# First norm tile by tile with its key columns loaded apart, and expert gate and up matrices in 16384-byte runs

## What was changed

Three parts.

1. The first norm: each tile is squared, rooted (with scale and bias folded in), inverted and scaled on its own. The gain vector loads right after the first tile of x and before the constants. The 128 key columns of the first weight block load apart, ahead of the constant table, and the other 512 after it. TensorE transposes the four full tiles first, then makes the bias line, then runs the key group; the sample tile is transposed after that group.
2. Gate and up matrices: partition p holds rows 8p to 8p+7, one contiguous run of 16384 bytes, where it held rows 4p to 4p+3 of each half of the matrix, two runs of 8192. Down matrices stay.
3. The ffn norm writes its row in two halves of the new order, so that the same gather and transposes serve.

```diff
@@ class Norm
             def act(self, act, link):
-                ss, ms = SM[:, 0:NT], SM[:, 8:8 + NT]
+                nc.scalar.activation(SM[:, 17:18], SM[:, 18:19], ACT.Sqrt)
                 for t in range(NT):
                     self.wait_x(act, t)
                     r = rows(t)
-                    link(nc.scalar.activation(self.JUNK[0:r, :], X[0:r, t, :], ACT.Square, accum_out=ss[0:r, t:t + 1]))
-                nc.scalar.activation(SM[:, 16:17], part[:, 0:1], ACT.Square).then_inc(n_squares, 1)
-                act.wait_ge(n_means, self.at(1, 1))
-                nc.scalar.activation(SM[:, 24:24 + NT], ms, ACT.Sqrt).then_inc(n_roots, 1)
+                    nc.scalar.activation(self.JUNK[0:r, :], X[0:r, t, :], ACT.Square, accum_out=SM[0:r, t:t + 1])
+                    nc.scalar.activation(SM[:, 16:17], SM[:, 18:19], ACT.Square).then_inc(n_squares, 1)
+                    act.wait_ge(n_squares, t + 1)
+                    nc.scalar.activation(SM[0:r, 24 + t:25 + t], SM[0:r, t:t + 1], ACT.Sqrt, scale=1.0 / D, bias=SM[0:r, 200:201]).then_inc(n_roots, 1)
+                    if t >= 2:
+                        self.copies(act, t - 2)
+                self.copies(act, NT - 2)
+                self.copies(act, NT - 1)
             def dve(self, dve, link):
-                dve.wait_ge(n_squares, self.at(1, 1))
-                nc.vector.tensor_scalar(ms, ss, 1.0 / D, EPS, ALU.mult, ALU.add).then_inc(n_means, 1)
-                dve.wait_ge(n_roots, self.at(1, 1))
-                link(nc.vector.reciprocal(rr, rt))
                 for t in range(NT):
+                    r = rows(t)
+                    dve.wait_ge(n_roots, t + 1)
+                    link(nc.vector.reciprocal(SM[0:r, 32 + t:33 + t], SM[0:r, 24 + t:25 + t]))
                     self.scale(dve, t)
@@ class Ffn, scale
-                nc.vector.scalar_tensor_tensor(out=self.HN[t][0:r, :], in0=X[0:r, t, :], scalar=SM[0:r, 32 + t:33 + t], in1=FG[0:r, :],
-                                               op0=ALU.mult, op1=ALU.mult).then_inc(f_h_ready, 1)
+                for h in range(2):
+                    mine = lambda v: v.rearrange("n (p h c) -> n h p c", h=2, c=4)[:, h]
+                    last = nc.vector.scalar_tensor_tensor(out=self.HN[t][0:r, h * HB:(h + 1) * HB].rearrange("n (p c) -> n p c", c=4), in0=mine(X[0:r, t, :]),
+                                                          scalar=SM[0:r, 32 + t:33 + t], in1=mine(FG[0:r, :]), op0=ALU.mult, op1=ALU.mult)
+                last.then_inc(f_h_ready, 1)
@@ mixer_sp
-            sp.dma_start(KC[:, :], A["keep"]).then_inc(keep_in, 16)
             for t in range(TT):
                 sp.dma_start(X[:, t, :], A["x_prompt"][0, t * 128:(t + 1) * 128, :]).then_inc(x_in[t], 16)
+                if t == 0:
+                    norm0.sp(sp)
+                    sp.dma_start(KC[:, :], A["keep"]).then_inc(keep_in, 16)
             sp.dma_start(X[0:NS_, TT, :], A["x_sample"][:, 0, :]).then_inc(x_in[TT], 16)
-            norm0.sp(sp)
+            sp.dma_start(WQA[:, :, 512:640], wi[:, :, 512:640]).then_inc(E["wqa_in"], 16)
             sp.dma_start(M["mc"], A["mixc"]).then_inc(E["mc_in"], 16)
-            sp.dma_start(WQA, wi[:, :, 0:640]).then_inc(E["wqa_in"], 16)
+            sp.dma_start(WQA[:, :, 0:512], wi[:, :, 0:512]).then_inc(E["wqb_in"], 16)
@@ mixer_pe
+            pe.wait_ge(keep_in, 16)
+            for t in range(TT):
+                norm0.turn(pe, t)
             pe.wait_ge(E["mc_in"], 16)
 ...
-            norm0.pe(pe)
-            pe.wait_ge(n_copied, HALVES)
-            pe.wait_ge(E["cbuf_copied"], 1)
+            pe.wait_ge(n_copied, 2 * TT)
 ...
                 for k in range(KT):
                     product(g, k)
+                if g == 0:
+                    norm0.turn(pe, TT)
+                    pe.wait_ge(E["wqb_in"], 16)
+            pe.wait_ge(n_copied, HALVES)
+            pe.wait_ge(E["cbuf_copied"], 1)
@@ mixer_dve
+            norm0.dve(dve, link)
             dve.wait_ge(E["line_made"], 1)
             link(V.tensor_copy(M["line"][0:AH, :], P[0:AH, 7, 0:384]))
             V.tensor_copy(M["sbias"][0:AH, :], M["line"][0:AH, 127:256]).then_inc(E["line_out"], 1)
-            norm0.dve(dve, link)
@@ load_weights
-                src = src.rearrange("(h p c) f -> p h c f", h=2, p=128)
+                src = src.rearrange("(p h c) f -> p h c f" if i < 2 else "(h p c) f -> p h c f", h=2, p=128)
                 sp.dma_start(dst, src).then_inc(loaded[f"{n}{u}"], 16)
```

More of the change, by code:

```diff
@@ L178, in __call__ @@
                 self.eng.wait_ge(self.s, self.base + self.n)
-        n_gain_in, n_squares, n_means, n_roots, n_h_ready, n_turned, n_copied = (
-            sem(f"norm_{x}") for x in "gain_in squares means roots h_ready turned copied".split())
+        n_gain_in, n_squares, n_roots, n_h_ready, n_turned, n_copied = (
+            sem(f"norm_{x}") for x in "gain_in squares roots h_ready turned copied".split())
         HALVES = 2 * TT + 1
@@ L245, in dve @@
             def dve(self, dve, link):
-                ss, ms, rt, rr = SM[:, 0:NT], SM[:, 8:8 + NT], SM[:, 24:24 + NT], SM[:, 32:32 + NT]
-                dve.wait_ge(n_squares, self.at(1, 1))
-                nc.vector.tensor_scalar(ms, ss, 1.0 / D, EPS, ALU.mult, ALU.add).then_inc(n_means, 1)
-                dve.wait_ge(n_roots, self.at(1, 1))
-                link(nc.vector.reciprocal(rr, rt))
                 for t in range(NT):
+                    r = rows(t)
+                    dve.wait_ge(n_roots, t + 1)
+                    link(nc.vector.reciprocal(SM[0:r, 32 + t:33 + t], SM[0:r, 24 + t:25 + t]))
                     self.scale(dve, t)
-            def pe(self, pe):
-                for t in range(NT):
-                    self.turn(pe, t)
         f_squares, f_means, f_roots, f_h_ready, f_turned, f_copied, f_wr_in, f_gain_in, f_folded, f_logits = (
@@ L413, in build @@
         M["spw"] = M["kt"].rearrange("p t h d -> p (t h d)")
-        names = """wqa_in wqk_in wva_in wg_in wv_in wog_in wo_in mc_in sink_in wc_in rel_in gmr_in cbuf_in rel_set line_made
+        names = """wqa_in wqb_in wqk_in wva_in wg_in wv_in wog_in wo_in mc_in sink_in wc_in rel_in gmr_in cbuf_in rel_set line_made
                    line_out m_row line_stored bias_in cbuf_turned cbuf_copied pads_set ones_set dense dense_copied
@@ L560, in mixer_pe @@
             nc.tensor.matmul(P[0:AH, 7, 0:384], M["rel"][0:33, :], cat("bucket")[0:33, :], start=True, stop=True).then_inc(E["line_made"], 1)
-            pe.wait_ge(keep_in, 16)
             pe.wait_ge(E["cbuf_in"], 16)
@@ L883, in mixer_act @@
             link = Chain(act, act_seq)
-            act.wait_ge(keep_in, 16)
             act.wait_ge(small_set, 1)
             norm0.act(act, link)
-            for t in range(NT):
-                norm0.copies(act, t)
             cp = lambda o, i: nc.scalar.activation(o, i, ACT.Copy)
@@ L1073, in mixer_dve @@
             V = nc.vector
-            V.memset(SM[:, :], 0.0).then_inc(small_set, 1)
+            V.memset(SM[:, 0:200], 0.0)
+            V.memset(SM[:, 201:256], 0.0)
+            V.memset(SM[:, 200:201], EPS).then_inc(small_set, 1)
             V.memset(M["rel"][32:33, :], -BIG).then_inc(E["rel_set"], 1)
+            norm0.dve(dve, link)
             dve.wait_ge(E["line_made"], 1)
@@ L1437, in mixer_dve @@
             return link.n
-        norm0 = Norm(0, A["norm_mix"][0], M["ht"], M["hn"], M["gain"], 0, AR[:, 0:D], lambda e, t: e.wait_ge(x_in[t], 16))
+        norm0 = Norm(0, A["norm_mix"][0], M["ht"], M["hn"], M["gain"], 5, M["qa"].rearrange("p a b -> p (a b)")[:, 0:D], lambda e, t: e.wait_ge(x_in[t], 16))
         bf16 = mybir.dt.bfloat16
@@ L1960, in moe_dve @@
                 V.memset(lg, 0.0)
-                V.memset(SM[:, 200:201], EPS)
                 V.tensor_scalar(m5[:, 11, :], count_row[:, 0:NT], 256.0, -SKIP, ALU.mult, ALU.add)
```

## The program it belongs to

```python
def rmsnorm(x, g):
    y = xf * lax.rsqrt(jnp.mean(xf * xf, axis=-1, keepdims=True) + EPS)
    return (y * g).astype(x.dtype)

# layer 0:  h = rmsnorm(x, norm_mix[0]);  z = h @ w_in;  qa, ka, va, qk_pre, v_pre, gates, og = split(z)
#           window attention and mLSTM on them, output projection, residual
# layer 1:  rmsnorm, Conformer convolution, residual
# after each: x = x + hier_moe(rmsnorm(x, norm_ffn[layer]), ...)
def expert_block(args):            # 32 experts, top 2, w_eg/w_eu (1024, 512), w_ed (512, 1024)
    xblk, e = args
    hid = jax.nn.silu(xblk @ w_eg[e]) * (xblk @ w_eu[e])
    return hid @ w_ed[e]
# at the end rmsnorm(x, norm_final)
```

## Baseline

| what | value |
|---|---|
| median of 3 executions | 1675.57 us (1672.82 to 1676.64) |
| profiled execution, its own time | 1675.23 us |
| its span in the profile | 1673.5 us |
| TensorE matmul busy | 1346.4 us (80%) |
| VectorE, ScalarE, GpSimd busy | 465.7, 338.6, 316.0 us |
| DMA, mean over the span | 286 GB/s, 477.83 MB |
| mean granted TensorE clock | 0.937 |

### Its profile

The page is one execution under the profiler, slowest core; times in us unless marked ns, Lnnn a source line. Parts: engine busy times, 40 slices in busy tenths (PEclk is TensorE's granted clock), DMA queues, the critical chain, the costliest instruction groups (busy, mean ns, idle before and its releaser), DMA issues. The chain is left out here.

```text
span 1673.5 us, 20802 instructions
## 1 busy us (share of the span) xinstructions
PE 1346.4 (80%) x7894; PEld 737.9 (44%) x7894; DVE 465.7 (28%) x988; ACT 338.6 (20%) x720; POOL 316.0 (19%) x413
## 2 busy tenths in 40 slices
PE   5999989948977777777756999894998777777871
PEld 3544555625544444444423444442554444444440
DVE  1067544240111010110117898524111101101004
ACT  3144233121100000000003555431111000000002
POOL 1110020101211111111103887101121111111110
PEclk9999868878999999999986999996999999999996
DMA  8810020469999999999986202306999999999994
GB/s 211 257 60 1 9 42 13 55 257 418 417 421 420 420 421 420 420 420 420 421 319 220 113 0 83 126 26 268 380 418 419 420 421 420 420 419 420 420 405 180
DMA packets 99156, 477.83 MB, mean 286 GB/s; under 512 B 25586, under 2 KB 28690, under 8 KB 49912
## 3 DMA queue, kind: packets, MB, share of 16 engines
q1 hardware_dynamic: 86040, 452.41, 66.9%
q0 software_dynamic: 13056, 24.62, 5.5%
HBM read 467.24 MB, written 28.27 MB: 296 GB/s over the span
## 5 line engine op out<-in xcount | busy, mean ns | idle before, releaser
L1622 PE MATMUL psum<-ring,arena 128*64 128x256 f32 x4096 | 471.5, 384 | 96.2 <-DMA ring<-in_w_expert_up 56.4
L1622 PEld LDWEIGHTS psum<-ring,arena 128*64 128x64 f32 x4096 | 294.6, 138 | 255.4 <-DMA ring<-in_w_expert_up 78.2
L1643 PE MATMUL psum<-ring,arena 128*64 128x512 f32 x1024 | 240.6, 612 | 77.7 <-issue 76.1
L1746 POOL COPY arena<-arena 128x1 int32 (+1 forms) x122 | 23.3, 191 | 794.6 <-DVE arena L1724 645.0
L1643 PEld LDWEIGHTS psum<-ring,arena 128*64 128x64 f32 x1024 | 80.0, 139 | 193.5 <-issue 189.8
L1724 DVE COPY arena<-psum 128x512 f32<-128x512 f32 x64 | 44.3, 692 | 328.0 <-PE psum L1643 328.0
L2201 PE MATMUL psum<-arena,ring 128*128 128x512 f32 x256 | 116.1, 605 | 1.5 <-PEq L121 1.5
L1715 DVE TENSOR_TENSOR arena<-psum,arena 128x256 f32<-128x256 f32 x64 | 27.2, 424 | 305.1 <-ACT arena L1687 305.1
L2161 POOL TENSOR_TENSOR ring<-ring 128x512 f32<-128x512 f32 x82 | 104.4, 1274 | 20.5 <-ACT ring L2361 9.9
L1681 ACT ACTIVATE arena<-psum 128x512 f32<-128x512 f32 x64 | 38.2, 597 | 322.1 <-PE psum L1609 322.1
L2473 DVE SCALAR_TENSOR_TENSOR psum<-arena,psum 128x512 f32<-128x512 f32 x129 | 97.4, 755 | 7.7 <-PE psum L2215 3.5
(11 more groups left out here) (422 smaller groups left out, 1205.1 us busy)
## 6 DMA issues: line engine op xcount, KB each, us to landing
ring<-in_w_expert_gate SPq DMA_DIRECT2D x64, 2048.0 KB, 34.3
ring<-in_w_expert_up SPq DMA_DIRECT2D x64, 2048.0 KB, 34.5
ring<-in_w_expert_down SPq DMA_DIRECT2D x64, 2048.0 KB, 34.4
ring<-in_w_pw SPq DMA_DIRECT2D x4, 2048.0 KB, 25.4
ring<-y_rows SPq DMA_DIRECT2D x16, 512.0 KB, 7.6
ring<-in_w_in_mix SPq DMA_DIRECT2D x3, 2048.0 KB, 42.7
ring<-in_w_out_mix SPq DMA_DIRECT2D x1, 4096.0 KB, 19.1
ring<-in_w_pw SPq DMA_DIRECT2D x1, 4096.0 KB, 13.2
```

Source lines behind the costliest of these rows:

```text
L1622: last = nc.tensor.matmul(P[q * CAP:(q + 1) * CAP, bank, 0:HF], Q["xt"][:, c, h, :], w[:, h, c, q * HF:(q + 1) * HF], start=(h == 0 and c ...
L1643: last = nc.tensor.matmul(P[q * CAP:(q + 1) * CAP, 4, :], Q["hidt"][:, c, h, :], ring(u)[2][:, h, c, q * HB:(q + 1) * HB], start=(h == 0 a ...
```

## Forecast, written ahead of the run

The prediction took a ScalarE, VectorE and TensorE chain to bound the start and DMA loading the expert loops. 1675.6 - 6 (start) - 8.5 (loops) + 0.3 (ffn scaling) = about 1661 us, range 1650 to 1671 us.

## On the chip

Faster: a run takes 0.88% less time than it did.

| | before | after |
|---|---|---|
| median | 1674.41 us (1672.74 to 1676.64, 6 runs) | 1657.57 us (1656.77 to 1666.70, 6 runs) |
| ratio after to before | | 0.9912, 95% interval 0.9892 to 0.9931 |
| profiled execution, its own time | 1675.23 us | 1656.77 us |
| span | 1673.5 us | 1655.0 us |

The kernel is about 0.9% faster, some 15 us by the ratio. The medians are 16.8 us apart; the ratio also counts the two longer executions after the change, of 1661.81 and 1666.70 us. The two profiled executions are 18.5 us apart, and the one after is the fastest of its six.

A forecast was written before the change was run, and what follows sets the result against it.

The forecast's parts named there:

- What bounds the start: Start: a ScalarE, VectorE and TensorE chain, behind the constant table, holds the first projection; from 27.06 to 20.5 us.
- What of it reaches the end: Start: the removed waits lie on the path; 6.5 us earlier, bias line may give back 0.5, term -6 us.
- What bounds the loops: Expert loops: DMA saturated, share 1.01 at 420 GB/s; loading rate is time, and TensorE has room to follow.
- The size of that term: Expert loops: 16384-byte runs take 616 ns, not 624; 1.3% of two thirds of 960 us, -8.5 us.
- the forecast line: DMA run times: line through 103 ns for 2560 bytes and 312 ns for 8192, giving 616 ns for 16384.
- the loop term: Expert loops: -8.5 us from loading gate and up in 16384-byte runs.
- The price: Ffn norm: scaling becomes two strided operations per tile, perhaps 0.3 us more over both layers.
- The way to the other side: Loops: longer runs fetched less evenly, 410 instead of 420 GB/s, adding 16 us, 1685 us; chance of slower 0.04.

## Looking back

### Why the prediction was right

It forecast 1661 us, 14.6 less, from two terms: 6 us at the start and 8.5 in the mixture loops. The kernel took 1657.57 us, by the ratio 14.7 less (11.6 to 18.1), by the medians 16.8. Both mechanisms were right. That the sum comes so close to the ratio is partly luck, since the terms by themselves are known less well: the traces give 7 and 11.4 us, the times of kernels with one part alone 5.2 and 7.5 us.

**What bounds the start.** The prediction said that the chain of ScalarE, VectorE and TensorE up to the first projection, held by the constant table, lies on the path, and gave 20.5 us for the first projection. The trace shows 20.10 us, against 27.06 before. The path was the forecast one, with two small misses that cancel. The last full tile's square was put at 13.5 us, 2 us later for the gain vector's load ahead of it, and began at 14.15: the squares of the second and third tile had waited for data until 9.35 and 11.72 us, at least 1.6 and 2.4 us later than before. From that square to the first projection 7 us were forecast and 5.95 measured. The terms named for the tile itself add up to 6.0 us; the sample tile's 1.6 us and a pair of copies, which were named as well, would have made it 8.8, and ScalarE did that work while VectorE and TensorE were busy with the tile. From 11.72 to 20.04 us ScalarE had no wait.

The transposes ahead of the bias line are needed for the gain: with them behind it again, and so behind the constant table, the first projection started at 26.95 us and none of the 7 us was left (1.45 us of that because the table itself came later than before the change). They are not enough either: with the norm in one piece the new order could have given about 2.1 us, an estimate from the 2.13 us that ScalarE's root waited for VectorE before; no run measured it. The separate loading of the key columns is worth 2 us of the 7: with the block loaded whole, the projection started at 21.95 us.

**What of it reaches the end.** 6 us were forecast, 0.5 of the 6.5 lost to a later bias line. The start alone gave a ratio of 0.9969, 5.2 us (2.3 to 8.2). That agrees with the forecast, but doesn't show whether all of it arrives or half a microsecond is lost. The stretch from the first projection to the first expert product took 355.2 us before and 355.1 after, and between 353.9 and 359.5 us in the profiled executions of six other variants of the kernel; one part of that is a single wait of TensorE for GpSimd's scaling of the output gates, about 4.5 us in some of them and 1.8 in others.

**What bounds the loops.** The prediction said that loading does, at a DMA share of 1.01, and that TensorE could follow a faster one. So it was: the loops became shorter by 6.1 and 5.3 us, and in a kernel with the new runs alone by 5.7 and 5.8; with the start alone they kept their length (481.8 and 471.0 us against 481.2 and 471.3).

**The size of that term.** The cost of a run was drawn from two rows of the kernel before: 2560-byte runs at 397 GB/s and 8192-byte runs at 420. That gave 616 ns for 16384 bytes; at 424 GB/s with a third of the bytes still in 8192-byte runs of 312 ns, the trace gives 615. The fixed part is 9 ns a run, where the forecast line had 8. It held from 4096 to 16384 bytes: gate and up in 4096-byte runs came to 412 GB/s and made the kernel 0.65% slower than before; down matrices in long runs too came to 426. The records of single runs lie on one line as well: 163.6, 314.6 and 616.4 ns for 4096, 8192 and 16384 bytes. The Trainium skill, "DMA: Bandwidth & Descriptors", section "Bandwidth", states about 10.5 ns per packet as the floor of a 4 KB transfer issued from GpSimd. No run here made such a transfer, and the 9 ns are the part of a run that doesn't grow with its bytes, in 2 MB loads issued by SyncE, so the nearness of the two figures tests neither. The same section works out a ceiling of 435.2 GB/s from the SBUF ports; no loop here came above 426.

**The step that missed.** It is the size of the loop term: 8.5 us were forecast and the loops of the two profiled executions differ by 11.4. The rate accounts for 9 of them: 64 experts at 0.14 us. The other 2 were not traced to a cause. In whole times the miss doesn't show: the kernel with the new runs alone was 7.5 us faster (4.7 to 10.4), and in its profiled execution other stretches took back 3 of the loops' 11.5 us, the tail above all, which was 3.4 us longer since VectorE waited longer for loads of result rows.

**The price.** The strided scaling in two operations was put at 0.3 us over both layers. A tile takes 1.42 us instead of 1.28. If only the last tile of each layer is waited for, that makes 0.3 us; it is too little to be seen in the times.

**The way to the other side,** a loading rate of 410 GB/s through longer runs, did not happen; the rate moved the other way with every lengthening.

The main cause of the 15 us is thus in two parts: in the mixture loops, which the DMA engines bound, 7.5 to 11.4 us come from halving the number of runs of two matrices in three, at 9 ns a run and engine; at the start 5 to 7 us come from a norm that is made tile by tile together with transposes that no longer wait for a constant table.

### What to carry to other kernels

Where the DMA share stands at 1 and the rate is flat, count the runs (here they told from 4096 to 16384 bytes): two stretches of the same trace with different run lengths give the cost of one, and the layout of a weight over the partitions can often be chosen so that a partition's share is one run, if the other factor's rows are put in the same order where they are written anyway. At the start of a kernel, look for work that stands in an engine's program ahead of the critical chain and waits for a load that the chain doesn't need, and move it behind. Splitting a norm by tile was worth nothing here as long as the engine that comes next in the chain was not free to take the first tile.

### What the runs showed that was not expected

- SyncE was held for 4.4 us (median) at each gate load when a load had 256 runs, for 4.3 us when gate and up had 128, and never (0.33 us) when all three had 128; these are the loads of layer 0. The time from issue to landing was 27.0 us with gate and up in 4096-byte runs, 34.4 before the change and 42.6 with it, which fits more loads standing in the queue (an estimate: at 4.9 to 5.1 us a matrix that is 5, 7 and nearly 9 matrices). The profile's chain of waits names "DMA ring<-in_w_expert_gate" with 15% after and "SPq" with 18% before, for the same bound: the DMA share is 1.01 in both.
- A moving operand of TensorE that takes two columns and skips two cost little: 387 ns for a 128x256 product, 379 ns with neighbouring columns.
- ScalarE loaded its table once at the start after the change, at 0.75 us, since the first function asked for is the root and the squares then needed no other; before, it loaded one for the squares and one for the root, 1.28 us each.
- The same kernel stage moves by microseconds from one execution to the next: the constant table came at 15.16 us before and at 17.26 us in the kernel that differs only in the mixture's runs, and the tail after the last expert took between 32.7 and 36.3 us over all eight profiled kernels. Differences of 2 us are read from the stretch that the change acts on, not from the total.
